# A later second scatter half in the routed experts, a Sqrt of a constant column ahead of each norm, and the first tile's root ahead of the second tile's squares

**Profile.** How to read it: one execution, slowest core, us unless ns; L and a number is a source line. 1 busy time by engine, 2 the same in 40 slices (tenths; PEclk the granted TensorE clock), 3 DMA queues, 4 the chain that set the end, 5 groups by cost and what they waited for, 6 DMA issues and landing times. The chain is left out here.

```text
span 3097.0 us, 39311 instructions
## 1 busy us (share of the span) xinstructions
PE 2894.9 (93%) x15789; PEld 2281.6 (74%) x15789; DVE 1898.5 (61%) x2304; ACT 1448.2 (47%) x1833; POOL 13.5 (0%) x13
## 2 busy tenths in 40 slices
PE   8999899999999999999999989999789999899798
PEld 5799799797667676676766767558667777757796
DVE  4655455546788888888888832334554544445675
ACT  4211254444676666666666733223243333343554
POOL 0000000000000000000000000000000000000000
PEclk9999799998999999999999999999689999999899
DMA  5300365645998998989989972310022222200352
GB/s 183 130 1 1 150 233 189 259 150 212 365 351 334 357 344 335 358 334 351 344 338 362 355 303 87 90 47 4 6 71 95 96 83 95 82 35 28 123 188 97
DMA packets 94032, 585.88 MB, mean 189 GB/s; under 512 B 20400, under 2 KB 21504, under 8 KB 24480
## 3 DMA queue, kind: packets, MB, share of 16 engines
q1 hardware_dynamic: 92704, 581.52, 50.6%
q10 hardware_dynamic: 1152, 1.88, 0.2%
HBM read 582.31 MB, written 1.05 MB: 188 GB/s over the span
## 5 line engine op out<-in xcount | busy, mean ns | idle before, releaser
L2291 DVE TENSOR_TENSOR s_w_low<-weight_ring,s_w_high 128x2048 fp32r<-128x2048 f32 x336 | 759.7, 2289 | 129.3 <-ACT s_w_high L2231 125.5
L2231 ACT ACTIVATE s_w_high<-weight_ring 128x2048 fp32r<-128x2048 f32 x336 | 630.2, 1909 | 132.3 <-PE bank L2213 105.8
L262 DVE TENSOR_TENSOR s_w_low<-weight_ring,s_w_high 128x1024 fp32r<-128x1024 f32 x254 | 309.1, 1222 | 224.9 <-ACT s_w_high L244 224.0
L244 ACT ACTIVATE s_w_high<-weight_ring 128x1024 fp32r<-128x1024 f32 x254 | 266.8, 1053 | 307.9 <-PE bank L642 275.5
L2213 PE MATMUL bank<-s_w_high,s_x_low 128*96 128x512 f32 x896 | 355.9, 397 | 7.2 <-issue 7.2
L642 PE MATMUL bank<-s_x_high,s_w_low 128*128 128x256 f32 (+1 forms) x1056 | 340.4, 322 | 23.0 <-DVE s_x_low L723 14.8
L2213 PE MATMUL bank<-s_w_high,s_x_high 128*96 128x512 f32 x896 | 356.3, 398 | 0.0
L2213 PE MATMUL bank<-s_w_low,s_x_high 128*96 128x512 f32 x896 | 353.9, 395 | 0.0
L642 PE MATMUL bank<-s_x_low,s_w_high 128*128 128x256 f32 (+1 forms) x1056 | 338.9, 321 | 0.0
L642 PE MATMUL bank<-s_x_high,s_w_high 128*128 128x256 f32 (+1 forms) x1056 | 338.6, 321 | 0.0
L642 PEld LDWEIGHTS bank<-s_x_high,s_w_low 128*128 128x128 f32 x1056 | 203.6, 193 | 41.0 <-DVE s_w_low L262 21.4
(11 more groups left out here) (510 smaller groups left out, 4602.6 us busy)
## 6 DMA issues: line engine op xcount, KB each, us to landing
weight_ring<-moe_w SPq DMA_DIRECT2D x336, 1024.0 KB, 7.0
weight_ring<-ada_w SPq DMA_DIRECT2D x48, 1024.0 KB, 7.2
weight_ring<-ffn_up SPq DMA_DIRECT2D x44, 1024.0 KB, 4.8
weight_ring<-ffn_w_in SPq DMA_DIRECT2D x22, 1024.0 KB, 4.8
weight_ring<-ffn_down SPq DMA_DIRECT2D x22, 1024.0 KB, 4.8
weight_ring<-ffn_w_down SPq DMA_DIRECT2D x11, 1024.0 KB, 4.8
weight_ring<-w_rkv_cols SPq DMA_DIRECT2D x8, 1024.0 KB, 16.2
weight_ring<-moba_qk SPq DMA_DIRECT2D x8, 1024.0 KB, 12.5
```

Of the source, the lines that this page charges most:

```text
L244: K.nc.scalar.activation(self.hi[:, b, :], self.source(c, i), ACT.Copy).then_inc(*self.high.up())
L262: K.nc.vector.tensor_tensor(self.lo[:, b, :], self.source(c, i), self.hi[:, b, :], ALU.subtract)\
L2231: nc.scalar.activation(halves(whi, kind, n, i), raw(kind, n, i), ACT.Copy).then_inc(S["high"].h, 1)
L2291: V.tensor_tensor(halves(wlo, kind, n, i), raw(kind, n, i), halves(whi, kind, n, i), ALU.subtract)\
```

**Old kernel.**

| | before |
|---|---|
| median of 3 runs | 3096.33 us (3094.85 to 3098.14) |
| profiled execution, its span | 3098.8 us, 3097.0 us |
| TensorE busy | 2894.9 us (93%) |
| VectorE busy | 1898.5 us (61%) |
| ScalarE busy | 1448.2 us (47%) |
| granted TensorE clock, mean | 0.955 |
| routed experts, 950 to 1750 us of the span: TensorE busy in each 200 us | 197.89, 195.78, 197.89, 195.78 us |
| the same: VectorE busy, DMA share | 168 to 170 us, 0.91 to 0.93 |

**Computes.**

```python
def moe_swiglu(x, router, w_gate, w_up, w_down):
    ...
    for e in range(N_EXPERTS):
        out = out + gates[..., e:e + 1] * swiglu(x, w_gate[e], w_up[e], w_down[e])
    return out

def rms_norm(x, g):
    xf = x.astype(jnp.float32)
    y = xf * lax.rsqrt(jnp.mean(xf * xf, axis=-1, keepdims=True) + EPS)
    return (y * g.astype(jnp.float32)).astype(x.dtype)
```

**Modification.** The second half of a scatter is issued after weight pair 3 instead of pair 2, and its adds one pair later too. A new `table` issues a Sqrt of a column of ones, into a column that nobody reads, in `post_norm`, `adaln` and `passage`. In `passage`, tile 1's squares and total move behind tile 0's root and scaling. The junk column grows to eight, and its old users write the first one.

```diff
-        self.junk = sb("junk", [P, 1])
+        self.junk = sb("junk", [P, 8])
...
+        self.warmed = 0
...
+def table(K, act, fn):
...
+    n = 1 + K.warmed % 7
+    K.warmed += 1
+    K.nc.scalar.activation(K.junk[:, n:n + 1], K.ones[:, 0:1], fn)
...
@@ post_norm, scalar
+            table(K, act, ACT.Sqrt)
             act.wait_ge(*gained.at(1))
             K.a(act, nc.scalar.activation(gain[:, :], spare[:, 0:2 * KT], ACT.Copy))
             root(0)
@@ routed_experts, tensor
-                if e and p in (1, 2):
-                    scatter(e - 1, p - 1)
+                if e and p in (1, 3):
+                    scatter(e - 1, p // 2)
@@ routed_experts, vector
-            if 0 < e < NE and p in (1 + DEEP, 2 + DEEP):
-                add(e - 1, p - 1 - DEEP)
+            if 0 < e < NE and p in (1 + DEEP, 3 + DEEP):
+                add(e - 1, (p - DEEP) // 2)
@@ passage, scalar
-        for tt in range(min(2, tts)):
-            square(tt)
+        table(K, act, ACT.Sqrt)
+        square(0)
         for s in range(tts + (2 if nxt else 0)):
             if s < tts:
                 act.wait_ge(*summed.at(s + 1))
                 nc.scalar.activation(root[:, s:s + 1], root[:, s:s + 1], ACT.Sqrt).then_inc(*rooted.up())
+            if s == 0:
+                square(1)
@@ passage, vector
         total(0)
         for s in range(tts + (2 if nxt else 0)):
-            if s + 1 < tts:
+            if 0 < s < tts - 1:
                 total(s + 1)
...
                 K.v(dve, last)
+            if s == 0:
+                total(1)
```

More of the change, by code:

```diff
@@ L1953, in _ @@
                 for s in (K.dense_hid, K.dense_added, K.dense_turned):
-                    K.v(dve, V.memset(K.junk[:, :], 0.0), s)
+                    K.v(dve, V.memset(K.junk[:, 0:1], 0.0), s)
             @block.scalar
@@ L2345, in vector @@
         for n in range(2):
-            V.memset(K.junk[:, :], 0.0).then_inc(K.used.h, 1)
+            V.memset(K.junk[:, 0:1], 0.0).then_inc(K.used.h, 1)
             dve.wait_ge(K.used.h, u0 + n + 1)
@@ L3391, in _ @@
             rotate(ckv[:, 0:TT, P:160], lambda f, ax: rope[:, :, f, ax, :], TT)
-            K.v(dve, V.memset(K.junk[:, :], 0.0), spun)
+            K.v(dve, V.memset(K.junk[:, 0:1], 0.0), spun)
             for tt in range(TT):
@@ L3406, in _ @@
                        lambda f, ax: bc(rope[:, tt, f, ax, :].unsqueeze(1), [P, H, 8]), H)
-                K.v(dve, V.memset(K.junk[:, :], 0.0), turned)
+                K.v(dve, V.memset(K.junk[:, 0:1], 0.0), turned)
             for n in range(8):
```

**Effect.** New time over old: 0.9895, so faster.

The changed kernel took 3064.25 us (median of 4 runs, 3054.86 to 3069.68) against 3095.59 us for the kernel before beside it (3090.73 to 3098.14): a ratio of 0.9895, 95% interval 0.9871 to 0.9919, so about 31 us less by the medians. The forecast of 3076 us was 12 us too high, and the lower end of its range, 3071 us, was 7 us too high. The two profiled executions have spans of 3097.0 and 3063.9 us, 33.1 us apart.

The account below looks back on a forecast made before the run. TensorE was taken to bound the kernel where the scatter moves, and the norm's chain in the passages. 13 us from the scatter's wait and 7 us from the passages made 20 us, so 3076 us, range 3071 to 3084 us.

Parts of the forecast that it names:

- The step that failed: Routed experts: the fourth bank's wait for the first add, 14.8 us over seven experts, should go; 13 us counted.
- The discount: Routed experts: weights not split in time could take some of the freed time, so 13 of 14.8 us counted.
- The passages: Norm chains before TensorE's turns: 1.9 us two-tile, 1.7 and 0.7 us four-tile, 2.8 us kernel end; 7 us.
- The reason for no gain that the forecast named: Experts: VectorE falls behind, TensorE waits for low parts, about 3097 us; chance of a time within 0.2%: 0.06.
- The early roots of the two other places: Table loads in post_norm and adaln have TensorE work beside them; nothing counted for them.

**Why the prediction was right in its direction and mechanism, and too small in size.**

**The main cause.** The second half of each expert's scatter no longer waits for VectorE's first add, which frees its bank. That is 19.8 us of the 33.1 us between the profiled executions. The stretch from the first expert's result to the eighth's fell from 888.85 to 869.09 us, and with this move alone to 869.08 us. With this move alone the kernel took 3076.09 us against 3100.5 us for the kernel before beside it.

**The step that failed.** The forecast of 20 us priced that wait as 13 of 14.8 us: the idle time shown, 2.1 us in each of seven experts, less a discount for weights that might not be split in time. What the wait was worth is 19.8 us. The term was too small for three reasons.
- The discount was not due. After the change TensorE is busy for 200.00 of 200 us in each window between 800 and 1600 us, VectorE for 170 to 175 us, and no wait for a low part came in the place of the old one.
- A wait costs more than its idle time. Products start every 0.23 us but are shown as 0.39 us long, so the idle time leaves out part of the delay, and the first product behind the wait is slow: 2.4 us for 2.1 us shown. Seven times 2.37 us (127.06 less 124.69 us from expert to expert) is 16.6 us.
- Behind two of the seven waits TensorE fell to half clock, 1.2 instead of 2.4 GHz, and those experts took 128.6 us instead of 127.1 us: twice 1.56 us, 3.1 us in all. 16.6 and 3.1 us are the 19.7 us found.

That the half clock belongs to the waits is shown by taking them away and by making them longer. Without them (the change, the move alone, and the change without the Sqrt of a constant column) no trace has half clock between the first expert's result and the eighth's. With both adds one pair later and the scatter left in place the wait grew to 7.2 us, half clock came with all seven, and the stage grew by 46.8 us for 35.6 us of further idle time. Which of the shorter waits bring it, two of seven before and three of seven with the scatter put back in the changed kernel, is not explained by these runs.

The Trainium skill bears on this: its page "TensorE: Matmul & The Clock Gate", section 'Part 1: The HAM clock gate (the "warmup" mystery)', has a half-speed state as the default and activity as what releases it. The trace agrees in so far as the granted clock is 1.00 in the dense stage and 0.83 over the 10 us behind two of the waits; behind the other five it stayed at 1.00.

**The passages (the norms behind a projection, with the products that turn the normed tiles) were sized about right.** The forecast gave them 7 us: 1.9 us for the one of two tiles, 1.7 and 0.7 us for those of four tiles, 2.8 us at the end of the kernel. The first wait at the turn fell from 10.9 to 8.9 us, from 6.8 to 5.1 us and from 5.7 to 5.1 us, and the chain behind the last product by 2.76 us: 7.0 us. By their whole lengths the three passages and the end became 8.7 us shorter (2.7, 2.6, 0.6 and 2.8 us). What the forecast left out is the turns behind the waits: in the two-tile passage they took 5.42 us after the change and 6.21 us before, and in the second four-tile one 1.0 us went at its last turns. That last microsecond is not there with the scatter put back in the changed kernel, where the four parts became 7.6 us shorter and the kernel took 3089.7 us against 3100.5 us, a gain of 5.3 to 14.6 us.

**The reason for no gain that the forecast named did not come.** VectorE did not fall behind with the adds one pair later.

**What is left.** 19.8 and 8.7 us are 28.5 of the 33.1 us between the profiled executions. Another 3.0 us lie in the layer of neighbourhood attention and mLSTM, where the change has no line: from VectorE's copy of a 128x32 bank to its last product on the normed rows it is 227.92 us before (1994.44 to 2222.36 us) and 224.89 us after (1973.98 to 2198.87 us), at a mean granted clock of 0.85 and 0.86. The same stretch became only 0.1 to 0.2 us shorter with the move alone or with the scatter put back, so neither part of the change gives it by itself; in the changed kernel without the Sqrt of a constant column it is 3.0 us shorter too. Why the clock was higher there is not known. The forecast had no such term, and whether these 3 us are luck or come with both parts together is open. The remaining 1.6 us are spread over pieces of under 0.7 us.

**The table loads.** In the passages the early root (the Sqrt of a constant column, which loads the root's table ahead of need) was worth 0.9 us of the two-tile wait and 0.6 us of the second four-tile one: without it, with the order kept, the waits were 9.8 and 5.7 us. By the whole lengths it was worth 2.8 us of the 8.7 us. The early roots of the two other places were counted as nothing, and no run has them alone. The traces show no gain there: the first expert's result, which comes after all of `post_norm`, lies at 908.34 us before and 908.13 us after. From the eighth expert's result to the copy at 1994.44 us, with `adaln` in between, the time fell by 0.5 us, and by 0.5 us as well with the move alone, which has no early root.

The Trainium skill, page "ScalarE: Activation LUTs", section "What ACT_TABLE_LOAD costs", gives about 1283 ns for the load and 1380 ns more for a drain. The load of 1.28 us is in the trace; the drain is not, since without the early roots the root of the two-tile passage started 0.02 us behind the load, and the load 0.02 us behind the squares.

**What to carry to other kernels.**

In a stage where TensorE is all but full, the idle time that the list of waits gives is too low a price for a wait: here 14.8 us of idle time were worth 19.8 us. The trace before held the better price: the product behind the wait started 2.28 us late against the usual spacing and took 0.11 us longer, 2.39 us in all, and two experts were 1.56 us longer than the others, so 7 times 2.39 and 2 times 1.56 us, 19.8 us. The distance between the same mark in two rounds of the loop then checks it. Where one consumer must free a bank before the producer goes on, one more step of other work between the two can remove the wait altogether, if the consumer has room, as VectorE had here with 85% busy. In a norm by tiles, give the first tile its root before the second tile's squares, and load the root's table while the engine waits for the products anyway.

**What the runs showed of the hardware that was not expected.**

A wait of only 2.1 us, in a stage that is otherwise dense, brought half clock with it in two of seven cases. In the changed kernel with the scatter put back it came in three of seven: in the same two places (128.6 us from expert to expert in the third and the fifth) and at the seventh wait, with a granted clock of 0.83 over 10 us. Waits of 7.2 us brought it in seven of seven.

The time of a run goes with its mean granted clock. The changed kernel took 3054.86 us at 0.961, 3065.69 us at 0.957 and 3069.68 us at 0.956; the kernel before ran from 3087.3 us at 0.957 to 3106.03 us at 0.951. A spread of 15 to 19 us between executions of one program on one core thus goes with a lower mean clock; which is the cause was not tested.
